# The transpose and gating of attention blocks moved from TensorE and VectorE to a transfer and GpSimd

### What does this kernel compute?

```python
def sliding_window_gqa_sinks(q, k, v, sinks):     # blocks of 128 queries, 16 heads of 64, 2 kv heads
    scores = jnp.einsum("bnqkgd,bnskd->bnkgqs", qb, kb) * scale
    scores = jnp.where(mask, scores, -jnp.inf)     # band of 128 keys
    m = jnp.maximum(jnp.max(scores, axis=-1, keepdims=True), sink)
    p = jnp.exp(scores - m)
    denom = jnp.sum(p, axis=-1, keepdims=True) + jnp.exp(sink - m)
    p = (p / denom).astype(v.dtype)
    out = jnp.einsum("bnkgqs,bnskd->bnqkgd", p, vb)
    return out.reshape(b, s, ATTN_WIDTH)           # 1024 wide

def odd_mixer(y, cos, sin, w_in, b_in, sinks, w_out, b_out):
    proj = y @ w_in + b_in
    q, k, v, z = jnp.split(proj, ...)
    ...
    attn = sliding_window_gqa_sinks(q, k, v, sinks)
    return (attn * jax.nn.silu(z)) @ w_out + b_out

# reference: x -> layer 0 (pooling and convolution mixer) -> h + odd_mixer(norm(h)) -> rms_norm
```

### What does the change do?

The normalised attention `attn` of a block is transposed by a transfer into a new tile `aT`, issued by SP; GpSimd multiplies it with the gates into `ag`. TensorE's step `fa` does nothing any more, and both halves of a block's output projection stand in the period after: half 0 near its start, half 1 near its end.

```diff
@@ layer1_tensor_order (c = n - 2, d = n - 3)
         if n % 2:
-            period = [("sv", n, 0), ("pt", b, 0), ("op", d, 1), ("sv", n, 1), ("fill", 0, 0), ("pt", b, 1), ("fill", 0, 0),
-                      ("fa", c, 0), ("fill", 0, 0), ("fill", 0, 0), ("sv", n, 2), ("op", c, 0), ("sv", n, 3)]
+            period = [("sv", n, 0), ("pt", b, 0), ("op", d, 0), ("sv", n, 1), ("fill", 0, 0), ("pt", b, 1), ("fill", 0, 0),
+                      ("fa", c, 0), ("fill", 0, 0), ("fill", 0, 0), ("sv", n, 2), ("op", d, 1), ("sv", n, 3)]
             period += fills(n + 1)[:1]
         else:
-            period = [("sv", n, 0), ("pt", b, 0), ("op", d, 1), ("sv", n, 1), ("fill", 0, 0), ("fill", 0, 0), ("fa", c, 0),
-                      ("sv", n, 2), ("pt", b, 1), ("fill", 0, 0), ("sv", n, 3), ("op", c, 0), ("fill", 0, 0)]
+            period = [("sv", n, 0), ("pt", b, 0), ("op", d, 0), ("sv", n, 1), ("fill", 0, 0), ("fill", 0, 0), ("fa", c, 0),
+                      ("sv", n, 2), ("pt", b, 1), ("fill", 0, 0), ("sv", n, 3), ("op", d, 1), ("fill", 0, 0)]
@@ STEP_US, AFTER
-STEP_US = {"sv": 0.75, "pt": 0.0, "fa": 0.5, "op": 1.95, "k": 1.75, "q": 1.75, "z": 1.75, "v": 1.85}
+STEP_US = {"sv": 0.75, "pt": 0.0, "fa": 0.0, "op": 1.95, "k": 1.75, "q": 1.75, "z": 1.75, "v": 1.85}
-    "fa": [("DVE", "ga", 0.1)],
+    "fa": [("SP", "fa", 0.1), ("POOL", "ga", 4.8)],
@@ SP
+            if what == "fa":
+                e.wait_ge(*sig["nrm"].of((i, 3)))
+                if i:
+                    e.wait_ge(*sig["gate"].of(i - 1))
+                e.dma_start(out=aT[:], in_=attn[:, i % 2, :], transpose=True).then_inc(*sig["aTd"].inc(i))
@@ TensorE
-            if what == "fa":
-                e.wait_ge(*sig["nrm"].of((i, 3)))
-                transposes(("aT", i), [("gate", i)], attn[:, i % 2, :], [5])
@@ VectorE
                     if m >= 2 and y == 0:
-                        e.wait_ge(*mm.of(("aT", m - 2)))
+                        e.wait_ge(*sig["aTd"].of(m - 2))
...
-            if what == "ga":
-                t, st = divmod(i, 4)
-                e.wait_ge(*mm.of(("aT", i)))
-                e.wait_ge(*sig["zs"].of((t, 7)))
-                if i >= 3:
-                    e.wait_ge(*mm.of(("op", 1, i - 3, 1)))
-                tt(ag[:, i % 3, :, :], ps[:, bank_of[("aT", i)], :].bitcast(BF16).rearrange("p (k t) -> p k t", k=8),
-                   zg[:, t % 3, :, 128 * st:128 * st + 128], ALU.mult).then_inc(*sig["gate"].inc(i))
@@ GpSimd (the step before it is "pl", the one behind it "fr")
+            if what == "ga":
+                t, st = divmod(i, 4)
+                e.wait_ge(*sig["aTd"].of(i))
+                e.wait_ge(*sig["zs"].of((t, 7)))
+                if i >= 3:
+                    e.wait_ge(*mm.of(("op", 1, i - 3, 1)))
+                e.tensor_tensor(out=ag[:, i % 3, :, :], in0=aT[:], in1=zg[:, t % 3, :, 128 * st:128 * st + 128],
+                                op=ALU.mult).then_inc(*sig["gate"].inc(i))
```

More of the change, by code:

```diff
@@ L90 @@
     "ident", "ropd", "foldV", "whist", "chist", "yTd", "y1d", "scan", "pcor", "pool", "abig", "cu", "v1", "v2",
-    "gz", "resid", "init1", "neg", "cmb", "mx", "nm", "den", "rcp", "nrm", "gate", "rt", "vd",
+    "gz", "resid", "init1", "neg", "cmb", "mx", "nm", "den", "rcp", "nrm", "rt", "vd",
     "idf", "mtri", "rs0", "rs", "uhead", "utail", "wtail", "chead", "ctail", "bmul", "ka", "kb", "kr", "kcy", "qad",
-    "dm", "pu", "pl", "bout", "fin",
+    "dm", "gate", "pu", "pl", "bout", "fin",
 )
@@ L100 @@
     + ["qd%d" % i for i in range(8)] + ["qr%d" % i for i in range(2)]
-    + ["xk%d" % i for i in range(2)] + ["pT%d" % i for i in range(2)]
+    + ["xk%d" % i for i in range(2)] + ["pT%d" % i for i in range(2)] + ["aTd"]
 )
@@ L358, in write_program @@
     attn = sbuf(a1, "attn", [128, 2, 1024], BF16)
+    aT = sbuf(a1, "aT", [128, 8, 128], BF16)
     junk = sbuf(a1, "junk", [128, 1024], BF16)
```

### Where does the old version spend its time?

How to read it: one execution, slowest core, us unless ns; L and a number is a source line. 1 busy time by engine, 2 the same in 40 slices (tenths; PEclk the granted TensorE clock), 3 DMA queues, 4 the chain that set the end, 5 groups by cost and what they waited for, 6 DMA issues and landing times.

```text
span 1606.5 us, 30487 instructions; the slowest of 8 cores (1598.8 to 1606.5 us)
## 1 busy us (share of the span) xinstructions
PE 1475.8 (92%) x8776; PEld 722.7 (45%) x8776; DVE 862.5 (54%) x1596; ACT 710.7 (44%) x1399; POOL 539.0 (34%) x923
## 2 busy tenths in 40 slices
PE   3989999999999999999998899768999998999875
PEld 2444444444444444444446444324444444444432
DVE  3346455454464464464455445235776676767663
ACT  3234343343343243253334322235656676676662
POOL 2321121221231231221213231163546645656454
PEclk9999999999999999999999999889999999999987
DMA  7992300201201101102003009463675667566631
GB/s 153 183 184 44 111 1 34 99 1 53 79 1 73 60 14 73 46 14 79 1 16 118 20 7 173 159 180 106 119 187 146 162 172 149 145 176 139 145 99 66
DMA packets 113994, 152.19 MB, mean 95 GB/s; under 512 B 72760, under 2 KB 81688, under 8 KB 109992
## 3 DMA queue, kind: packets, MB, share of 16 engines
q1 hardware_dynamic: 109656, 124.67, 28.8%
q0 software_dynamic: 3744, 25.17, 9.3%
q10 hardware_dynamic: 432, 0.41, 0.1%
HBM read 106.02 MB, written 51.00 MB: 98 GB/s over the span
## 4 chain that ended last, share of the span: by engine, by line
PE 77%; DMA 6%; issue 5%; DVE 4%; ACT 3%; POOL 3%; SPq 1%; DVEq 0%; POOLq 0%; ACTq 0%
PE ps L589 40%; PE ps L669 14%; PE ps L684 10%; PE ps L769 5%; PE ps L596 2%; PE ps L730 2%; DMA y1s<-wpl 2%; DMA tq<-tabd 1%; PE ps L748 1%; DMA PF<-P 1%; ACT P L776 1%; DMA XP<-Kc 1%; PE ps L750 1%; POOL h L1322 1%; DVE ag L916 1%
## 5 line engine op out<-in xcount | busy, mean ns | idle before, releaser
L589 PE MATMUL ps<-yT,we 128*128 128x512 bf16 (+1 forms) x3456 | 695.2, 362 | 4.8 <-DVE yT L916 2.7
L589 PEld LDWEIGHTS ps<-yT,we 128*128 128x128 bf16 x3456 | 321.0, 98 | 362.3 <-issue 10.3
L684 PE MATMUL ps<-yL,w 128*128 128x512 bf16 (+1 forms) x1096 | 257.0, 387 | 11.0 <-DVE rt L919 10.1
L669 PE MATMUL ps<-wo,big 128*128 128x512 bf16 x1056 | 235.0, 381 | 4.0 <-DVE big L916 3.1
L776 ACT ACTIVATE P<-ps,nm 128x128 bf16<-128x128 f32 x512 | 145.1, 374 | 75.1 <-DVE nm L919 74.1
L916 DVE TENSOR_TENSOR h<-ps,h 128x512 f32<-128x512 f32 x130 | 89.8, 691 | 155.6 <-PE ps L669 130.5
L684 PEld LDWEIGHTS ps<-yL,w 128*128 128x128 bf16 x1096 | 104.9, 100 | 131.7 <-issue 23.5
L669 PEld LDWEIGHTS ps<-wo,big 128*128 128x128 bf16 x1056 | 102.6, 98 | 124.0 <-issue 8.3
L1233 POOL TENSOR_TENSOR big<-SW,SZ 128x512 bf16<-128x512 f32 (+1 forms) x72 | 84.8, 1177 | 219.3 <-DVE SW L916 217.7
L919 DVE SCALAR_TENSOR_TENSOR SZ<-SU,cstt,SZ 128x512 f32<-128x512 f32 (+1 forms) x144 | 101.8, 707 | 79.1 <-ACT SZ L776 67.5
L916 DVE TENSOR_TENSOR SU<-ps,SZ 128x512 f32<-128x512 f32 (+1 forms) x72 | 46.6, 647 | 173.5 <-PE ps L589 148.0
(11 more groups left out here) (112 smaller groups left out, 1558.4 us busy)
## 6 DMA issues: line engine op xcount, KB each, us to landing
h<-x_ext SPq DMA_DIRECT2D x33, 512.0 KB, 7.6
h1d<-h SPq DMA_DIRECT2D x32, 512.0 KB, 2.9
h<-h1d SPq DMA_DIRECT2D x32, 512.0 KB, 5.5
out<-h SPq DMA_DIRECT2D x32, 512.0 KB, 3.1
y1d<-y1s SPq DMA_DIRECT2D x33, 256.0 KB, 2.1
yL<-y1d SPq DMA_DIRECT2D x33, 256.0 KB, 4.8
we<-wB POOLq DMA_DIRECT2D x8, 1024.0 KB, 15.5
qd<-qs SPq DMA_DIRECT2D x64, 128.0 KB
```

Source lines behind the costliest of these rows:

```text
L589: r = e.matmul(out=ps[:, b, 0:n], lhsT=wk[:, kc, :], rhs=src(kc), start=kc == 0, stop=kc == 7)
L669: r = e.matmul(out=ps[:, bk, :], lhsT=big[:, kc, 128 * st:128 * st + 128], rhs=wo[:, kc, 512 * nh:512 * nh + 512], start=o == 0, stop=o == 15)
L684: r = e.matmul(out=ps[:, b, 0:n], lhsT=wk[:, kc, :], rhs=src(kc), start=kc == 0, stop=kc == 7)
```

### How long did it take before?

| | |
|---|---|
| time, 3 runs | 1611.1 us median (1610.46 to 1706.15) |
| the profiled execution: its own time | 1608.04 us |
| its span, slowest core (all cores) | 1606.5 us (1598.8 to 1606.5) |
| TensorE busy | 1475.8 us, 92% |
| VectorE, ScalarE, GpSimd busy | 862.5 us, 710.7 us, 539.0 us |
| chain of waits, share of the span | PE 77%, DMA 6%, issue 5%, DVE 4%, ACT 3%, POOL 3% |

### What happened to the run time?

Change in run time: +3.2%.

The kernel became slower: 1662.6 us median against 1610.8 us, ratio 1.032, 95% interval 1.028 to 1.035. The profiled execution itself took 1658.5 us; its slowest core spans 1657.0 us. In some executions the cores of one die were granted a lower clock and took some per cent longer; the ratios leave those out.

A forecast was written before the change was run, and what follows sets the result against it. TensorE was taken to set the second layer's pace, with its transposes in its queue and in the bank the value products need. 1611 - 22 + 5 + 5 gave about 1599 us, range 1578 to 1636.

The forecast's parts named there:

- The gain: Second layer, TensorE: without the transposes and the wait for VectorE's gate multiply, 0.7 us a block, 22 us, is saved.
- The overlap: Ahead of the output projection: half a period more hides the 6.8 us of transfer and product in most blocks.
- The end: At the kernel's end nothing hides transfer and product: 4.4 + 2.35 - 0.62 - 0.69, about 5 us added.
- The 5 us of delayed masks and late gates: GpSimd's queue: 54 us more work, in order behind late transfers, delays masks and gates, taking 5 us off the gain.
- The other side: Every block, gate multiply delays masks or awaits a slow transfer: 2.35 us enter TensorE's path, near 1650 us; over 2% slower: 0.17.

### Why was the prediction wrong?

It foresaw 1599 us, a little faster; measured were 1662.6 us. The main cause is the order of SP's queue, which issues one transfer after the other, once the new transfer stands in it. In the middle blocks the reload of the residual h1 waits there for a store to land, ahead of the tables, the keys and the exponentials P; near the end the attention's transfer waits for the normalisation, ahead of the next block's P. With the same work and these two places changed (the reload of h1 behind the tables and the key transfers; near the end the attention's transfer behind those of P) the kernel took 1.005 times the time before (1.003 to 1.007) instead of 1.032.

- **The gain: the transposes and the gate multiply set TensorE's pace, and 0.7 us a block, 22 us in all, come back.** This step failed: nothing came back. With the transposes gone and neither the transfer nor GpSimd's product in their place, the kernel took 1.003 times the time before (1.001 to 1.004). The 0.62 us a block that the transposes were busy overlapped with the matmuls beside them: without them TensorE's busy time in 16 blocks fell from 241.0 to 238.4 us, 0.16 us a block (mean of eight cores). The 11.6 us of waiting for the gate multiply were there, but the wait behind them took their place: 15.4 us for the normalisation, 2.1 before. The busy time of the transposes was counted as a gain without asking what TensorE would wait for next. Some gain may be hidden in that run, where VectorE's multiply from SBUF ran long at times, in sum 8 to 20 us a core; but on the core where that was only 1.9 us in the 16 middle blocks, they took 256.7 us, against 255.0 before and 252.7 with the transposes left in and the projection later alone.
- **The overlap: half a period more covers the 6.8 us of transfer and product, so that they stay off the path in most blocks.** The lengths were right, even shorter: 3.5 us to land, 2.12 us for the product. But off the path was taken to mean without cost, and what a waiting transfer does to those behind it in its queue was put at nothing. With the transfer issued but its data unread the kernel still took 1.027 times the time before, so the landing is not the main cost.
- **The end: nothing hides them there, about 5 us.** The place was right, the size and the reason were not: the last ten blocks lost 28 us. A term paid once was reckoned where each block pays, and not for the length of transfer and product: SP's queue holds P's transfers of the next block behind the attention's transfer (48.5 us of waiting in the queue; GpSimd waits 24.4 us for P, 5.9 before), so two blocks no longer overlap. Putting the transfer behind them gave 151.2 us for this stretch in the mean of the eight cores, against 148.3 before and 176.3 with the change.
- **The 5 us of delayed masks and late gates.** The middle 16 blocks lost 17 us on core 0. They were looked for in GpSimd's queue, where a part does arise: without the transfer these blocks still took 264.1 us, against 256.0 before (mean of eight cores). But all of it hangs on the order of SP's queue: the reload of h1 moved back alone took them to 253.7 us (253.0 on core 0). The reload waits for a store to land, 45.4 us in the queue against 20.1 before (mean of eight cores, as the next); that came with the later projection and cost nothing by itself (54.5 us of waiting, 1.001 times the time). With the added transfers in the queue the keys left 3.2 us after they were ready, 0.7 before. The prediction read the waits of the engines that compute, and none of the queue that was to get 32 more entries.
- **The other side: the gate multiply holds the masks back on every block, near 1650 us.** The time was close, by luck, since the mechanism was a small part: with the multiply on VectorE the kernel still took 1.023 times the time before (1.016 to 1.030).

Open: why the last ten blocks still take 3.4 us more with both places changed, where by the profiles the last 0.5% lies; and how the loss divides between queue and product, since each counts only while the other is late. Without the transfer the product seems to cost 0.8 points (1.011, 1.002 to 1.020, against 1.003), which the times do not tell from nothing; with both places changed all of the change together costs 0.5.

The Trainium skill, DMA: Bandwidth & Descriptors, section "Anatomy of one DMA — SWDGE (gpsimd) path", says that the DMA engines do not wait on semaphores and that a wait happens on the issuing sequencer before dispatch. The trace agrees for SP: near the end of the changed kernel it issued nothing from 1569.85 us until the attention's transfer went at 1577.61 us, and the transfers of P came only behind it.

### What carries over to other kernels?

Before a transfer is put into a queue, read that queue's own waits and list what stands behind the new entry: an entry that waits holds everything behind it, whether or not its data are used (1.027 times the time with the new transfer unread, 1.032 with it read). The costly entry need not be the new one: here the reload's wait of some 50 us was free until the new transfer came into the queue. An order planned from one engine's durations has to be looked at again where that engine's work thins out, as at the end of a pipeline. Work taken from the busiest engine is a gain only as far as it did not overlap, and only as far as the next wait; a run with the work gone and nothing put in its place prices that.

### What did the runs show of the hardware?

TensorE's clock can add to a long wait. In the change, core 3, TensorE did nothing from 1550 to 1554 us, and the projection that followed was granted 0.50, which is 1.2 GHz:

```profile
1550.00:1554.00 4.00, 0.00 (x0) 0.00 (x0) 0.00 (x0) 0.61 (x3) 4.00 (x4) 0.50 0.47 164
1554.10:1558.00 3.90, 3.85 (x10) 1.37 (x11) 0.00 (x0) 1.15 (x1) 0.57 (x1) 0.50 0.25 95
```

Its eight matmuls took 3.62 us there, and 1.89 us at 1515 us, where the granted clock was 1.00. Over the last ten blocks of core 0 the granted clock was 0.79, against 0.89 before. In the 16 middle blocks the same 1600 matmuls kept TensorE of core 0 busy 243.4 us at a granted 0.97, and 238.8 us at 0.99 with both orders changed: 4.6 us of the 17 lost there.

A VectorE product whose operands are both in SBUF can stand still while GpSimd works. The gate multiply with one operand in PSUM took at most 0.69 us in the kernel before, on any core. With both in SBUF, in the kernel with neither transfer nor GpSimd product, it took 4.77 us once on core 3, and GpSimd was busy without a gap then. VectorE, and GpSimd in the same microseconds:

```profile
1266.09 4.77 DVE L914 TENSOR_TENSOR ag<-attn,zg 128x1024 bf16<-128x1024 bf16 x1
```

```profile
1266.02 1.08 POOL L1306 TENSOR_SCALAR_AFFINE_SELECT PL<-PF 128x1024 bf16<-128x1024 bf16 x1
1267.08 2.48 POOL L1272 TENSOR_TENSOR qs<-rt 128x512 bf16<-128x512 f32 x2
1269.53 0.21 POOL L1278 TENSOR_TENSOR dm<-nm,vect 128x16 f32<-128x16 f32 x1
1269.69 0.39 POOL L1263 COPY Kbd<-Kbd 128x256 bf16<-128x256 bf16 x1
1270.03 0.28 POOL L1264 COPY vaug<-vaug 128x130 bf16<-128x130 bf16 x1
1270.28 1.53 POOL L1304 TENSOR_SCALAR_AFFINE_SELECT PU<-PF 128x1024 bf16<-128x1024 bf16 x1
```

The Trainium skill, SBUF — State Buffer, section "SBUF: two separate sides", says that a VectorE operation with two SBUF inputs and a GpSimd operation that reads SBUF share a pair of ports as an exclusive lock: whichever starts first has it for its whole instruction, and the other is blocked. The trace agrees: the product, begun 0.07 us after GpSimd's mask, ends 0.55 us after GpSimd's last copy (1270.31 us), and the mask that GpSimd began 0.03 us before that copy's end took 1.53 us instead of 1.08. Why the product stood through six GpSimd instructions and not through one, no run shows.
